# One convolution channel tile split between TensorE and VectorE, its sample products on GpSimd, and the last expert's outputs scaled and spread by halves

## The chip, the cores and the metric

The kernel runs on one core of a Trainium2 chip. The core has TensorE (PE, matrix products into PSUM banks), VectorE (DVE), ScalarE (ACT), GpSimd (POOL) and SyncE (SP, which issues most of the weight loads); they run side by side and wait for each other through semaphores. The metric is the device time of one execution in microseconds, as the median over several runs.

## The reference

One inference step of a two-layer trunk for 256 prompt tokens and 8 sample tokens, width 1024. Layer 0 mixes tokens with a gated MLP, layer 1 with a Conformer convolution; both layers have cross-attention over 256 memory tokens, layer 0 a dense SwiGLU and layer 1 a mixture of eight experts of which each token takes two. What the change touches, in the reference's own lines:

```python
def conformer_conv(h, buf, w_pw1, w_dw, b_dw, ln_g, ln_b, w_pw2):
    a, gate = jnp.split(h @ w_pw1, 2, axis=-1)
    c = a * jax.nn.sigmoid(gate)
    ext = jnp.concatenate([buf.astype(c.dtype), c], axis=1)
    y = causal_depthwise(ext, w_dw) + b_dw          # 31 taps per channel
    y = jax.nn.silu(layernorm(y, ln_g, ln_b))
    return y @ w_pw2, ext[:, -CONV_STATE:]

    k = (mn @ w_k).reshape(b, m, XATTN_HEADS, XATTN_HEAD_DIM)   # memory keys
    v = (mn @ w_v).reshape(b, m, XATTN_HEADS, XATTN_HEAD_DIM)   # memory values

    for e in range(N_EXPERTS):
        out = out + gates[..., e:e + 1] * swiglu(h, w_gate[e], w_up[e], w_down[e])
    return rmsnorm(h, norm_final), conv_new, v_rows
```

## The kernel before

Activations lie with channels on the 128 partitions, in eight channel tiles (`KT`), and 264 columns (256 prompt tokens and 8 sample tokens). Every weight comes in pieces of 1 MB (`PIECES`) into a ring of six `raw` buffers. ACT copies a piece into `whi`, DVE puts the rest `raw - whi` into `wlo` (both called the split), and PE makes three products for each tile. The split of piece n+3 stands on ACT and DVE behind the work that belongs to piece n. The order on each engine is written out by hand; there is no scheduler.

Stage `pw1` (8 pieces) gives the convolution's input `ce` (prompt) and `se` (samples) by way of `glu`. The stages `k1` and `v1` (4 pieces each) are the memory keys and values of layer 1. They need nothing of the convolution, and the convolution is laid into them. Tiles 0 to 4 are DVE's: `conv_units` lists their 155 taps, one `scalar_tensor_tensor` each (L1844), 20 of them already under `pw1` (`EARLY`), the others behind the pieces of `k1` and `v1`. Tiles 5 to 7 are PE's: for every tap ACT writes a diagonal matrix `diag` (L1333, eight buffers), PE multiplies it with the shifted `ce` (L752, two passes a tap, a share of the 93 taps behind each piece), and at the end of a tile ACT brings the sum with its bias to `cv` (L1338).

For the sample tokens DVE makes, between `k1` and `v1`, eight products over the taps (L1864), eight reductions (L1868) and eight bias additions (L1871). DVE also takes the keys out of the banks (L1527), while ACT takes the values (L1206). Before `k1` starts, ACT and DVE write the memory's rows into `xh` and `xl` (`memory_hi` L1169, `memory_lo` L1591), behind everything that belongs to the last piece of `pw1`.

After `v1` PE turns the keys (16 transposes, L709) and ACT stores them from the bank (`kst`, L1136). Then comes the layer norm: `ln_a1` sums `cv` over the channels (L701, 16 passes over eight tiles), DVE subtracts the mean and squares (L1601 to L1605), `ln_b1` sums the squares, and `pw2` follows.

The experts' pieces are four matmuls deep, three products each (L1054 to L1056). In the last expert, chunk 6 of the hidden row has to be multiplied (L2048), turned by PE, and split again (`h_hi` L1412, `h_lo` L2006) before the last two down pieces can run. Then ACT scales the output by the gate in two halves of 512 columns (`oeh`, L1448), DVE makes the rests (`oel`, L2078), PE spreads them to the tokens in six products (`SCATTER`, three token tiles by two halves, L1074 and L1075), DVE adds them to `ytok` (L2086), and ACT and DVE make the final norm row tile by row tile (`finish`, L1472, L1475, L2126, L2128).

Of the kernel before, what the change touches and what calls it, by code (L numbers as in the profile page):

```python
# [12 lines left out]
P = 128  # L13
# [29 lines left out]

PE_CONV = (5, 6, 7)
DIAGS = 8


def conv_units():


    out, at = [], {k: 0 for k in range(KT - len(PE_CONV))}
    for j in range(TAPS):
        for k in range(4):
            out.append((k, j))
        if j >= 3:
            out.append((4, j - 3))
    out += [(4, j) for j in range(TAPS - 3, TAPS)]
    return out
# [4 lines left out]

PE_UNITS = [(k, j) for k in PE_CONV for j in range(TAPS)]

# [72 lines left out]
ROWS = (P, P, TS)  # L138
SCATTER = ((0, 0), (0, 1), (1, 0), (1, 1), (2, 0), (2, 1))

# [4 lines left out]
for _name, _count in (  # L145
    [("vec", 1), ("mem_t", 4), ("x_t", 8), ("ws_t", 2), ("ws_0", 1), ("rms_mix0", 1), ("k_tok0", 4), ("ln_a0", 1), ("ln_b0", 1),
     ("v_smp", 2), ("v_tok", 4), ("mixed", 4)] + [(n + "0", c) for n, c in _ATT]
    + [("rms_ffn0", 1), ("rms_mix1", 1), ("state_t", 4), ("pconv", len(PE_CONV)), ("k_tok1", 4), ("ln_a1", 1), ("ln_b1", 1), ("c_tok", 4)]
    + [(n + "1", c) for n, c in _ATT] + [("ya", 3), ("route", 1), ("yb", 3), ("pos", 2)]
):  # L150
    AUX[_name] = _n
    _n += _count
# [42 lines left out]
def build_step(nc, ctx, a, out):  # L195
# [12 lines left out]
    def sem(name):  # L208
# [140 lines left out]
        sem(n) for n in ("gate_done", "af_done", "glu_done", "diag_done", "diag_used"))  # L349
    y_stored = sem("y_stored")  # L350
    fin_start, fin_sum, fin_root, fin_done = (sem(n) for n in ("fin_start", "fin_sum", "fin_root", "fin_done"))
# [142 lines left out]
    def _(pool):  # L494
# [70 lines left out]
        pool.dma_start(out["conv_s"][0, :, 0:STATE - 1, :], a["state_conv"][0, :, 1:STATE, :]).then_inc(stored, 16)  # L565

        store_memory(1, kst1)
        pool.wait_ge(*job_out("c_tok", 3))
# [82 lines left out]
    def _(pe):  # L651
# [93 lines left out]
        def conv_share(n):  # L745

            for k, j in pe_share(n - FIRST["k1"]):
                u = PE_UNITS.index((k, j))
                if j == 0:
                    conv_bank[k] = aux("pconv", PE_CONV.index(k))  # L750
                pe.wait_ge(diag_done, u + 1)
                mm = pe.matmul(conv_bank[k][:, 0:TP], diag[:, u % DIAGS, :], ce[:, k, j:j + TP], start=(j == 0),  # L752
                               stop=(j == TAPS - 1))
                mm.then_inc(aux_ready if j == TAPS - 1 else diag_used, 1)

        def memory(i, hi, lo, post=None):
            product(f"v{i}", 4, hi, lo, None, True, post=post)
            pe.wait_ge(*stage_out(f"k{i}", 4))
            for j in range(4):
                y = aux(f"k_tok{i}", j)  # L760
                m, half = j // 2, j % 2
                for kk in range(4):
                    mm = turn(y[:, kk * P:(kk + 1) * P], kT[:, 4 * half + kk, m * P:(m + 1) * P], P)
                mm.then_inc(aux_ready, 1)

        product("k0", 3, mh[:, :, :], ml[:, :, :], start=1)
        channel_sum("rms_mix0", sq, {0: [(sq_done, SQ["mix0"])]})
        memory(0, mh[:, :, :], ml[:, :, :])
        x_hi, x_lo = xh[:, :, :], xl[:, :, :]
# [125 lines left out]
        for j in range(4):  # L895
            y = aux("state_t", j)
            half, kq = j // 2, j % 2
            for kk in range(4):
                mm = turn(y[:, kk * 120:(kk + 1) * 120], st_in[:, half, (4 * kq + kk) * P:(4 * kq + kk + 1) * P], 4 * STATE)
            mm.then_inc(aux_ready, 1)  # L900
        product("k1", 4, xh[:, :, 0:MEM], xl[:, :, 0:MEM], (x_done, XW["mem1"]), post=conv_share)
        memory(1, xh[:, :, 0:MEM], xl[:, :, 0:MEM], post=conv_share)

        channel_sum("ln_a1", cv, {5: [(samples_done, 1), job_out("pconv", 0)], 6: [job_out("pconv", 1)],
                                  7: [job_out("pconv", 2)], 0: [(conv_done, 1)]}, (5, 6, 7, 0, 1, 2, 3, 4))
        channel_sum("ln_b1", sq, pairs(4))
# [157 lines left out]
        def last_expert(ps):  # L1064

            e = EXPERTS - 1
            for i, (de, p) in enumerate(LAST_TURN):
                piece(ps, e, i, de, p, e % 2, last=True)
            pe.wait_ge(oel_done, 2 * ps + 2)
            for j, dst in enumerate((XB, TB, ACC[0], ACC[1], G[1], U[1])):  # L1070
                tt, half = SCATTER[j]
                n_rows = TT[tt][1]
                cols = slice(half * 512, (half + 1) * 512)
                pe.matmul(dst[0:n_rows, :], st[:, tt * P:tt * P + n_rows], oeh[:, cols], start=True, stop=False)  # L1074
                pe.matmul(dst[0:n_rows, :], st[:, tt * P:tt * P + n_rows], oel[:, cols], start=False,  # L1075
                          stop=True).then_inc(sca_ready, 1)
# [32 lines left out]
    def _(act):  # L1109
# [212 lines left out]
        def diag_free(u):  # L1322

            q = u // TAPS
            return (aux_ready, AUX["pconv"] + q + 1) if u % TAPS == TAPS - 1 else (diag_used, u - q + 1)

        def diags(n):

            for k, j in pe_share(n - FIRST["k1"]):
                u = PE_UNITS.index((k, j))  # L1330
                if u >= DIAGS:
                    act.wait_ge(*diag_free(u - DIAGS))
                act.activation(diag[:, u % DIAGS, :], ident[:, :], ACT.Copy,  # L1333
                               scale=vecs[:, k, V_DW + j:V_DW + j + 1]).then_inc(diag_done, 1)
                if j == TAPS - 1:
                    q = PE_CONV.index(k)
                    act.wait_ge(aux_ready, AUX["pconv"] + q + 1)
                    act.activation(cv[:, k, 0:TP], job_bank("pconv", q)[:, 0:TP], ACT.Identity,  # L1338
                                   bias=vecs[:, k, V_BDW:V_BDW + 1]).then_inc(job_out("pconv", q)[0], 1)

        normed_pieces("pw1", 8, "mix1", glu_gate)
        act.wait_ge(piece_done, FIRST["k1"])
        memory_hi(1, xh)
        for j in range(4):
# [4 lines left out]
                           ACT.Copy).then_inc(job_out("state_t", j)[0], 1)  # L1349
        pieces("k1", 4, diags)  # L1350
        act.wait_ge(vm_out, 16)
# [62 lines left out]
        def piece(ps, e, i, de, p, slot, last=False):  # L1414
# [7 lines left out]
            if kind == "u" and half == 0 and not opens:  # L1422
                h_hi(ps, x, c - 1, 1 - side)
            if last and kind == "d" and c == CH - 2 and half == 1:
                h_hi(ps, x, CH - 1, (7 * xs + CH - 1) % 2)
# [13 lines left out]
        def last_expert(ps):  # L1439
# [5 lines left out]
            act.wait_ge(ot_free, 7 * ps + e + 1)  # L1445
            act.wait_ge(piece_done, place_no(ps, e, len(LAST_TURN)))
            for half in range(2):
                act.activation(oeh[:, half * 512:(half + 1) * 512], ACC[half][:, :], ACT.Copy, scale=gr[:, 0:1])\  # L1448
                    .then_inc(oeh_done, 1)
# [18 lines left out]
        def finish(added):  # L1468

            for tt, n_rows in enumerate(ROWS):  # L1470
                act.wait_ge(y_added, added + 2 * tt + 2)
                act.activation(junk[0:n_rows, tt, :], ytok[0:n_rows, tt, :], ACT.Square,  # L1472
# [21 lines left out]
    def _(dve):  # L1494
# [341 lines left out]
        def conv_part(first, last):  # L1836

            for k, j in CONV[first:last]:
# [3 lines left out]
                else:  # L1842
                    own.until(conv_done_at[k])
                    own(dve.scalar_tensor_tensor(out=cv[:, k, 0:TP], in0=ce[:, k, j:j + TP], scalar=w, in1=cv[:, k, 0:TP],  # L1844
                                                 op0=ALU.mult, op1=ALU.add))
                conv_done_at[k] = own.count

        def glu_post(n):
            glu(n)
            o = n - FIRST["pw1"]  # L1850
# [6 lines left out]
        normed_pieces("pw1", 8, "mix1", glu_post)  # L1857
        memory_lo(1, xh, xl, x_done)

        def samples_conv():  # L1860

            dve.wait_ge(*job_out("state_t", 3))
            for k in range(KT):
                own(dve.tensor_tensor(sq[:, k, 0:TS * TAPS].rearrange("p (s j) -> p s j", s=TS), se[:, k, :, :],  # L1864
                                      vecs[:, k:k + 1, V_DW:NV].to_broadcast([P, TS, TAPS]), ALU.mult))
            for k in range(KT):
                own.settle(KT - 1)
                own(dve.tensor_reduce(cv[:, k, TP:T], sq[:, k, 0:TS * TAPS].rearrange("p (s j) -> p s j", s=TS), AX.X, ALU.add))  # L1868
            for k in range(KT):
                own.settle(KT - 1)  # L1870
                own(dve.tensor_scalar(cv[:, k, TP:T], cv[:, k, TP:T], vecs[:, k, V_BDW:V_BDW + 1], None, ALU.add))  # L1871
            own.settle()
            dve.sem_inc(samples_done, 1)

        keys_out_of_banks = to_sbuf(kT, 0)

        def with_conv(n):
            if n < FIRST["v1"]:
                keys_out_of_banks(n)
            o, left = n - FIRST["k1"], len(CONV) - 5 * EARLY  # L1880
# [157 lines left out]
        def piece(ps, e, i, de, p, slot, last=False):  # L2038
# [6 lines left out]
            if kind == "u" and half == 1:  # L2045
                dve.wait_ge(silu_done, chunk(ps, x, c) + 1)
                dve.wait_ge(piece_done, place_no(ps, e, i) + 1)
                dve.tensor_tensor(hb[:, side, :], hb[:, side, :], U[side][:, :], ALU.mult).then_inc(h_done, 1)  # L2048
            if last and kind == "d" and c == CH - 2 and half == 1:
                h_lo(ps, x, CH - 1, (7 * xs + CH - 1) % 2)  # L2050
# [120 lines left out]
```

## Time and profile before

| | us |
|---|---|
| median of 3 runs | 1797.43 (1796.29 to 1797.89) |
| the profiled execution | 1795.65 |
| its span, first to last instruction | 1793.9 |
| PE busy in the span | 1707.6 (95%) |
| DVE busy | 1399.1 (78%) |
| ACT busy | 1114.1 (62%) |
| POOL busy | 82.0 (5%) |

Busy times are summed over stages that have different limits; a stage is read from its own stretch of the trace. PE's busy time counts matmuls whose ends are modelled. The granted clock is a share of TensorE's full 2.4 GHz; its lower level is 1.2 GHz. The convolution's stretch lies between 524 and 644 us, the last expert's end between 1761 us and the end.

### The profile page before, as it was taken

What the parts mean: (1) busy time and instruction counts of PE and PEld (TensorE: products, weight loads), DVE (VectorE), ACT (ScalarE), POOL (GpSimd) and SP (SyncE); (2) the same over time, 40 slices, a digit from 0 to 9 for tenths busy, and PEclk for the clock granted to TensorE, in tenths of its full rate; (3) what the DMA queues carried; (4) which work ended last, traced back from release to release, by engine and by line L of the source; (5) the groups of instructions that cost most, each with busy time, mean ns of one, the idle gap of its engine ahead of it and who ended that gap; (6) DMA issues with size and microseconds to landing.
All of it is one profiled execution on the core that took longest, in us unless ns stands there. A gap on an engine that the chain in (4) does not pass through costs nothing.

```text
span 1793.9 us, 23613 instructions
## 1 busy us (share of the span) xinstructions
PE 1707.6 (95%) x9582; PEld 1468.1 (82%) x9582; DVE 1399.1 (78%) x1635; ACT 1114.1 (62%) x1175; POOL 82.0 (5%) x86
## 2 busy tenths in 40 slices
PE   7998899999999989879999999999999999999996
PEld 6988669999998877578888888888888888888875
DVE  6566856664679868547888998888889989888896
ACT  4543745443444547536777777777777777777774
POOL 1000110000000011100001000000010000000000
PEclk9999999999999989879999999999999999999998
DMA  9645845556652357547999999999999999999992
GB/s 328 217 156 174 306 165 160 175 171 199 208 166 86 104 184 243 199 142 280 378 367 381 375 372 384 369 378 381 368 378 377 371 385 370 376 380 370 379 385 94
DMA packets 286375, 505.92 MB, mean 282 GB/s; under 512 B 8294, under 2 KB 100806, under 8 KB 285716
## 3 DMA queue, kind: packets, MB, share of 16 engines
q1 hardware_dynamic: 271904, 449.41, 71.1%
q0 software_dynamic: 13856, 54.75, 8.4%
q8 instruction: 78, 1.28, 0.3%
q10 hardware_dynamic: 500, 0.18, 0.0%
q14 instruction: 37, 0.30, 0.0%
HBM read 491.93 MB, written 13.33 MB: 282 GB/s over the span
## 4 chain that ended last, share of the span: by engine, by line
PE 90%; DVE 5%; ACT 3%; issue 1%; DMA 1%; ACTq 0%; DVEq 0%; POOLq 0%
PE bank L1054 17%; PE bank L1056 17%; PE bank L1055 16%; PE bank L685 9%; PE bank L686 9%; PE bank L687 9%; PE bank L709 3%; PE bank L752 2%; PE bank L701 2%; PE bank L872 1%; DVE kv L1712 1%; PE bank L864 1%; PE bank L815 1%; PE bank L678 1%; PE bank L680 1%
## 5 line engine op out<-in xcount | busy, mean ns | idle before, releaser
L1964 DVE TENSOR_TENSOR wlo<-raw,whi 128x2048 fp32r<-128x2048 f32 x333 | 761.9, 2289 | 109.1 <-ACT whi L1403 108.2
L1403 ACT ACTIVATE whi<-raw 128x2048 fp32r<-128x2048 f32 x333 | 638.4, 1917 | 209.9 <-PE bank L1056 209.9
L1054 PE MATMUL bank<-whi,xeh 128*128 128x512 f32 x896 | 360.5, 402 | 1.9 <-DVE wlo L1964 1.3
L1056 PE MATMUL bank<-whi,xel 128*128 128x512 f32 x896 | 352.1, 393 | 0.0
L1055 PE MATMUL bank<-wlo,xeh 128*128 128x512 f32 x896 | 348.5, 389 | 0.0
L685 PE MATMUL bank<-xh,whi 128*128 128x264 f32 (+1 forms) x1056 | 308.1, 292 | 19.0 <-DVE xl L1576 8.0
L1505 DVE TENSOR_TENSOR wlo<-raw,whi 128x2048 fp32r<-128x2048 f32 (+1 forms) x93 | 211.6, 2276 | 132.3 <-ACT whi L1122 131.9
L686 PE MATMUL bank<-xl,whi 128*128 128x264 f32 (+1 forms) x1056 | 302.4, 286 | 0.0
L687 PE MATMUL bank<-xh,wlo 128*128 128x264 f32 (+1 forms) x1056 | 302.1, 286 | 0.0
L1122 ACT ACTIVATE whi<-raw 128x2048 fp32r<-128x2048 f32 (+1 forms) x93 | 175.8, 1890 | 143.1 <-PE bank L687 142.0
L685 PEld LDWEIGHTS bank<-xh,whi 128*128 128x128 f32 x1056 | 202.1, 191 | 21.8 <-issue 17.3
L686 PEld LDWEIGHTS bank<-xl,whi 128*128 128x128 f32 x1056 | 202.6, 192 | 1.2 <-issue 1.0
L687 PEld LDWEIGHTS bank<-xh,wlo 128*128 128x128 f32 x1056 | 201.5, 191 | 0.0
L1056 PEld LDWEIGHTS bank<-whi,xel 128*128 128x128 f32 x896 | 168.5, 188 | 39.1
L1054 PEld LDWEIGHTS bank<-whi,xeh 128*128 128x128 f32 x896 | 168.9, 189 | 34.8 <-DVE wlo L1964 2.9
L1055 PEld LDWEIGHTS bank<-wlo,xeh 128*128 128x128 f32 x896 | 168.9, 189 | 34.3
L1054 PE MATMUL bank<-whi,hTh 128*128 128x512 f32 x448 | 177.3, 396 | 1.9 <-DVE hTl L2006 1.9
L1056 PE MATMUL bank<-whi,hTl 128*128 128x512 f32 x448 | 176.3, 394 | 0.0
L1055 PE MATMUL bank<-wlo,hTh 128*128 128x512 f32 x448 | 174.7, 390 | 0.0
L1054 PEld LDWEIGHTS bank<-whi,hTh 128*128 128x128 f32 x448 | 84.6, 189 | 20.0 <-DVE wlo L1964 2.3
L1056 PEld LDWEIGHTS bank<-whi,hTl 128*128 128x128 f32 x448 | 84.5, 189 | 19.7
L1055 PEld LDWEIGHTS bank<-wlo,hTh 128*128 128x128 f32 x448 | 84.4, 188 | 18.8
(323 smaller groups left out, 1879.0 us busy)
## 6 DMA issues: line engine op xcount, KB each, us to landing
raw<-in_moe_w_gate SPq DMA_DIRECT2D x112, 1024.0 KB, 6.2
raw<-in_moe_w_up SPq DMA_DIRECT2D x112, 1024.0 KB, 6.6
raw<-in_moe_w_down SPq DMA_DIRECT2D x112, 1024.0 KB, 6.7
kv<-in_cache_mem_k POOLq DMA_DIRECT2D x16, 1024.0 KB, 7.2
raw<-in_b_w_pw SPq DMA_DIRECT2D x12, 1024.0 KB, 5.3
raw<-in_ffn_w_gate SPq DMA_DIRECT2D x11, 1024.0 KB, 5.3
raw<-in_ffn_w_up SPq DMA_DIRECT2D x11, 1024.0 KB, 5.3
raw<-in_w_xk SPq DMA_DIRECT2D x8, 1024.0 KB, 8.7
```

The costliest lines, as they stand in the source:

```text
L685: pe.matmul(y, w_hi[:, cols], x_hi, start=first, stop=False)
L686: pe.matmul(y, w_hi[:, cols], x_lo, start=False, stop=False)
L687: mm = pe.matmul(y, w_lo[:, cols], x_hi, start=False, stop=last)
L701: mm = pe.matmul(y[:, 0:T], ones[:, :], src[:, k, :], start=(k == order[0]), stop=(k == order[-1]))
L709: return pe.transpose(dst, src, ident[0:rows_, 0:rows_])
L1054: pe.matmul(y[:, :], x_hi, w_hi, start=starts, stop=False)
L1055: pe.matmul(y[:, :], x_hi, w_lo, start=False, stop=False)
L1056: mm = pe.matmul(y[:, :], x_lo, w_hi, start=False, stop=stops)
L1122: act.activation(whi[:, n % SPLIT, 0:w], raw[:, n % RAW, 0:w], ACT.Copy).then_inc(hi_done, 1)
L1403: act.activation(whi[:, n % SPLIT, :], raw[:, n % RAW, :], ACT.Copy).then_inc(hi_done, 1)
L1505: dve.tensor_tensor(wlo[:, n % SPLIT, 0:w], raw[:, n % RAW, 0:w], whi[:, n % SPLIT, 0:w].bitcast(F32), ALU.subtract).then_inc(lo_done, 1)
L1964: dve.tensor_tensor(wlo[:, n % SPLIT, :], raw[:, n % RAW, :], whi[:, n % SPLIT, :].bitcast(F32), ALU.subtract).then_inc(lo_done, 1)
```

## The change

The core of it: tile 5 of the convolution keeps 11 taps on PE, and DVE adds the other 20 after ACT has brought PE's sum to `cv`. The products for the samples go to POOL; the bias of all eight tiles is one addition. The keys are taken out of the banks by ACT, ahead of the diagonals of the same piece. `memory_hi` and `memory_lo` go ahead of the last `glu`; PE waits for `glu` by a wait of its own. The keys are turned behind `ln_a1`, which takes the tiles in the order 6, 7, 0 to 5. In the last expert, chunk 6 is turned and split one piece earlier, the first output half is scaled after the next-to-last piece, the spreading goes half by half, and `finish` starts a row tile when its second half is added.

```diff
 PE_CONV = (5, 6, 7)
+SHARED = 11
+PE_TAPS = {5: SHARED, 6: TAPS, 7: TAPS}
...
-    out, at = [], {k: 0 for k in range(KT - len(PE_CONV))}
+    out = []
     for j in range(TAPS):
         for k in range(4):
             out.append((k, j))
         if j >= 3:
             out.append((4, j - 3))
-    out += [(4, j) for j in range(TAPS - 3, TAPS)]
+        if j >= SHARED + 5:
+            out.append((5, j - 5))
+    for j in range(TAPS - 5, TAPS):
+        if j >= TAPS - 3:
+            out.append((4, j))
+        out.append((5, j))
...
-PE_UNITS = [(k, j) for k in PE_CONV for j in range(TAPS)]
+PE_UNITS = [(k, j) for k in PE_CONV for j in range(PE_TAPS[k])]
-SCATTER = ((0, 0), (0, 1), (1, 0), (1, 1), (2, 0), (2, 1))
+SCATTER = ((0, 0), (1, 0), (2, 0), (0, 1), (1, 1), (2, 1))
...
@@ gpsimd, ahead of store_memory(1, kst1)
+        pool.wait_ge(*job_out("state_t", 3))
+        pool.wait_ge(glu_done, KT)
+        for k in range(KT):
+            pool.tensor_tensor(sq[:, k, 0:TS * TAPS].rearrange("p (s j) -> p s j", s=TS), se[:, k, :, :],
+                               vecs[:, k:k + 1, V_DW:NV].to_broadcast([P, TS, TAPS]), ALU.mult).then_inc(taps_done, 1)
...
@@ tensor
                 if j == 0:
+                    pe.wait_ge(glu_done, KT)
                     conv_bank[k] = aux("pconv", PE_CONV.index(k))
...
-        memory(1, xh[:, :, 0:MEM], xl[:, :, 0:MEM], post=conv_share)
-        channel_sum("ln_a1", cv, {5: [(samples_done, 1), job_out("pconv", 0)], 6: [job_out("pconv", 1)],
-                                  7: [job_out("pconv", 2)], 0: [(conv_done, 1)]}, (5, 6, 7, 0, 1, 2, 3, 4))
+        product("v1", 4, xh[:, :, 0:MEM], xl[:, :, 0:MEM], None, True, post=conv_share)
+        channel_sum("ln_a1", cv, {6: [(samples_done, 1), job_out("pconv", 1)], 7: [job_out("pconv", 2)],
+                                  0: [(conv_done, 1)]}, (6, 7, 0, 1, 2, 3, 4, 5))
+        keys_turned(1)
...
-            pe.wait_ge(oel_done, 2 * ps + 2)
             for j, dst in enumerate((XB, TB, ACC[0], ACC[1], G[1], U[1])):
                 tt, half = SCATTER[j]
+                if tt == 0:
+                    pe.wait_ge(oel_done, 2 * ps + half + 1)
...
@@ scalar
-        normed_pieces("pw1", 8, "mix1", glu_gate)
-        act.wait_ge(piece_done, FIRST["k1"])
-        memory_hi(1, xh)
+        def memory_first(n):
+            if n == FIRST["k1"] - 1:
+                act.wait_ge(piece_done, FIRST["k1"])
+                memory_hi(1, xh)
+            glu_gate(n)
+        normed_pieces("pw1", 8, "mix1", memory_first)
...
-        pieces("k1", 4, diags)
+        def keys_post(n):
+            for o in range(2):
+                act.wait_ge(*tile_ready(n, o))
+                act.activation(kT[:, PIECES[n][3] // P + o, :], piece_bank(n, o)[:, 0:MEM], ACT.Copy).then_inc(tile_out(n, o)[0], 1)
+            diags(n)
+        pieces("k1", 4, keys_post)
...
@@ tensor, scalar and vector, the last expert's piece
-            if last and kind == "d" and c == CH - 2 and half == 1:
+            if last and kind == "d" and c == CH - 2 and half == 0:
...
-            act.wait_ge(piece_done, place_no(ps, e, len(LAST_TURN)))
             for half in range(2):
+                act.wait_ge(piece_done, place_no(ps, e, len(LAST_TURN)) - 1 + half)
                 act.activation(oeh[:, half * 512:(half + 1) * 512], ACC[half][:, :], ACT.Copy, scale=gr[:, 0:1])\
...
-                act.wait_ge(y_added, added + 2 * tt + 2)
+                act.wait_ge(y_added, added + 4 + tt)
...
@@ vector
                 else:
-                    own.until(conv_done_at[k])
+                    if k in conv_done_at:
+                        own.until(conv_done_at[k])
+                    else:
+                        dve.wait_ge(*job_out("pconv", PE_CONV.index(k)))
...
         def glu_post(n):
+            if n == FIRST["k1"] - 1:
+                memory_lo(1, xh, xl, x_done)
             glu(n)
...
-            dve.wait_ge(*job_out("state_t", 3))
             for k in range(KT):
-                own(dve.tensor_tensor(sq[:, k, 0:TS * TAPS].rearrange("p (s j) -> p s j", s=TS), se[:, k, :, :],
-                                      vecs[:, k:k + 1, V_DW:NV].to_broadcast([P, TS, TAPS]), ALU.mult))
-            for k in range(KT):
-                own.settle(KT - 1)
+                dve.wait_ge(taps_done, k + 1)
                 own(dve.tensor_reduce(cv[:, k, TP:T], sq[:, k, 0:TS * TAPS].rearrange("p (s j) -> p s j", s=TS), AX.X, ALU.add))
-            for k in range(KT):
-                own.settle(KT - 1)
-                own(dve.tensor_scalar(cv[:, k, TP:T], cv[:, k, TP:T], vecs[:, k, V_BDW:V_BDW + 1], None, ALU.add))
+            own.settle()
+            own(dve.tensor_tensor(cv[:, :, TP:T], cv[:, :, TP:T], vecs[:, :, V_BDW:V_BDW + 1].to_broadcast([P, KT, TS]), ALU.add))
...
-            if n < FIRST["v1"]:
-                keys_out_of_banks(n)
```

## Rows read from the trace of the kernel before

**Rows 1.** Busy time by stretch: each engine's us (instructions), clock, DMA share, GB/s.

```profile
530.06:537.36 7.30, 7.30 (x49) 7.30 (x50) 3.05 (x8) 3.67 (x11) 0.00 (x0) 0.77 0.48 146
575.26:623.77 48.51, 44.52 (x289) 40.77 (x288) 44.77 (x102) 22.65 (x59) 0.77 (x1) 1.00 0.32 109
1761.50:1776.60 15.10, 13.20 (x52) 10.06 (x50) 7.23 (x5) 5.81 (x5) 0.00 (x0) 0.89 0.00 0
```

**Rows 2.** Timeline of PE, convolution: start, us, line, tiles, count, idle before and releaser.

```profile
530.06 0.36 PE L685 MATMUL bank<-xh,whi 128*128 128x256 f32 x1 [4.04 <-DVE xl L1591]
537.36 4.91 PE L752 MATMUL bank<-ce,diag 128*128 128x256 f32 x22
...
575.26 0.47 PE L678 MATMUL bank<-whi,xh 128*128 128x256 f32 x1
582.05 1.13 PE L752 MATMUL bank<-ce,diag 128*128 128x256 f32 x4 [0.76 <-ACT diag L1333]
...
596.90 3.26 PE L752 MATMUL bank<-ce,diag 128*128 128x256 f32 x14 [0.94 <-ACT diag L1333]
...
626.78 3.83 PE L701 MATMUL bank<-cv,ones 128*128 128x264 f32 x16 [1.10 <-ACT kst L1136]
633.34 5.27 PE L701 MATMUL bank<-sq,ones 128*128 128x264 f32 x16 [2.73 <-DVE sq L1605]
```

**Rows 3.** Timeline of ACT where `pw1` ends.

```profile
524.48 1.91 ACT L1122 ACTIVATE whi<-raw 128x2048 fp32r<-128x2048 f32 x1 [3.17 <-PE bank L687]
526.30 3.29 ACT L1169 ACTIVATE xh<-memT,vecs 128x256 fp32r<-128x256 f32 x8
```

**Rows 4.** Timeline of DVE, from `memory_lo` to the layer norm.

```profile
529.43 3.25 DVE L1591 SCALAR_TENSOR_TENSOR xl<-memT,vecs,xh 128x256 fp32r<-128x256 f32 x8
...
579.74 2.69 DVE L1864 TENSOR_TENSOR sq<-se,vecs 128x248 f32<-128x248 f32 x8
582.36 2.62 DVE L1868 TENSOR_REDUCE cv<-sq 128x8 f32<-128x248 f32 x8
...
592.94 2.28 DVE L1505 TENSOR_TENSOR wlo<-raw,whi 128x2048 fp32r<-128x2048 f32 x1
595.14 6.81 DVE L1844 SCALAR_TENSOR_TENSOR cv<-ce,vecs,cv 128x256 f32<-128x256 f32 x17
...
613.78 7.19 DVE L1844 SCALAR_TENSOR_TENSOR cv<-ce,vecs,cv 128x256 f32<-128x256 f32 x17
...
630.64 0.43 DVE L1597 TENSOR_SCALAR stat<-bank 128x264 f32<-128x264 f32 x1 [2.08 <-PE bank L701]
```

**Rows 5.** Timeline of POOL, two stretches: its operations nearest to the new ones.

```profile
28.97 2.04 POOL L508 TENSOR_SCALAR_AFFINE_SELECT wsT<-wsT 128x1024 f32<-128x1024 f32 x1 [12.19 <-ACT wsT L1136]
...
472.75 0.30 POOL L560 MEMSET ce<- 128x240 f32 x1 [216.36 <-PE bank L687]
```

**Rows 6.** Timeline of DVE beside the first of these.

```profile
30.05 3.11 DVE L1505 TENSOR_TENSOR wlo<-raw,whi 128x2048 fp32r<-128x2048 f32 x1
```

**Rows 7.** Timeline of PE, the last expert's next-to-last piece.

```profile
1769.25 0.50 PE L1054 MATMUL bank<-whi,hTh 128*128 128x512 f32 x1 [1.89 <-DVE hTl L2006]
```

**Rows 8.** Timeline of ACT, from the last expert's outputs to the end.

```profile
1776.70 1.26 ACT L1448 ACTIVATE oeh<-bank,gr 128x512 fp32r<-128x512 f32 x2 [8.53 <-PE bank L1056]
1781.04 1.06 ACT L1472 ACTIVATE junk<-ytok 128x1024 f32<-128x1024 f32 x1 [3.07 <-DVE ytok L2086]
...
1785.41 0.29 ACT L1475 ACTIVATE small<-small 8x1 f32<-8x1 f32 x1
```

**Rows 9.** Timeline of DVE in the last expert and to the end.

```profile
1762.95 0.68 DVE L2048 TENSOR_TENSOR hb<-hb,bank 128x512 f32<-128x512 f32 x1
...
1777.42 1.41 DVE L2078 SCALAR_TENSOR_TENSOR oel<-bank,gr,oeh 128x512 fp32r<-128x512 f32 x2 [8.32 <-ACT oeh L1448]
1779.72 2.05 DVE L2086 TENSOR_TENSOR ytok<-ytok,bank 128x512 f32<-128x512 f32 x3 [0.89 <-PE bank L1075]
...
1787.20 1.27 DVE L2128 SCALAR_TENSOR_TENSOR yo<-ytok,small,grow 8x1024 f32<-8x1024 f32 x1
```

More of the change, by code:

```diff
@@ L147 @@
      ("v_smp", 2), ("v_tok", 4), ("mixed", 4)] + [(n + "0", c) for n, c in _ATT]
-    + [("rms_ffn0", 1), ("rms_mix1", 1), ("state_t", 4), ("pconv", len(PE_CONV)), ("k_tok1", 4), ("ln_a1", 1), ("ln_b1", 1), ("c_tok", 4)]
+    + [("rms_ffn0", 1), ("rms_mix1", 1), ("state_t", 4), ("pconv", len(PE_CONV)), ("ln_a1", 1), ("k_tok1", 4), ("ln_b1", 1), ("c_tok", 4)]
     + [(n + "1", c) for n, c in _ATT] + [("ya", 3), ("route", 1), ("yb", 3), ("pos", 2)]
@@ L349, in build_step @@
         sem(n) for n in ("gate_done", "af_done", "glu_done", "diag_done", "diag_used"))
-    y_stored = sem("y_stored")
+    y_stored, taps_done = sem("y_stored"), sem("taps_done")
     fin_start, fin_sum, fin_root, fin_done = (sem(n) for n in ("fin_start", "fin_sum", "fin_root", "fin_done"))
@@ L752, in conv_share, with keys_turned @@
                 mm = pe.matmul(conv_bank[k][:, 0:TP], diag[:, u % DIAGS, :], ce[:, k, j:j + TP], start=(j == 0),
[L753 to L757, printed above, removed]
+                               stop=(j == PE_TAPS[k] - 1))
+                mm.then_inc(aux_ready if j == PE_TAPS[k] - 1 else diag_used, 1)
+        def keys_turned(i):
             pe.wait_ge(*stage_out(f"k{i}", 4))
@@ L767, in _ @@
         channel_sum("rms_mix0", sq, {0: [(sq_done, SQ["mix0"])]})
-        memory(0, mh[:, :, :], ml[:, :, :])
+        product("v0", 4, mh[:, :, :], ml[:, :, :], None, True)
+        keys_turned(0)
         x_hi, x_lo = xh[:, :, :], xl[:, :, :]
@@ L1322, in diag_free @@
         def diag_free(u):
-            q = u // TAPS
-            return (aux_ready, AUX["pconv"] + q + 1) if u % TAPS == TAPS - 1 else (diag_used, u - q + 1)
+            k, j = PE_UNITS[u]
+            q = PE_CONV.index(k)
+            return (aux_ready, AUX["pconv"] + q + 1) if j == PE_TAPS[k] - 1 else (diag_used, u - q + 1)
         def diags(n):
@@ L1334, in diags @@
                                scale=vecs[:, k, V_DW + j:V_DW + j + 1]).then_inc(diag_done, 1)
-                if j == TAPS - 1:
+                if j == PE_TAPS[k] - 1:
                     q = PE_CONV.index(k)
@@ L1857, in _ @@
         normed_pieces("pw1", 8, "mix1", glu_post)
-        memory_lo(1, xh, xl, x_done)
         def samples_conv():
-            dve.wait_ge(*job_out("state_t", 3))
             for k in range(KT):
-                own(dve.tensor_tensor(sq[:, k, 0:TS * TAPS].rearrange("p (s j) -> p s j", s=TS), se[:, k, :, :],
-                                      vecs[:, k:k + 1, V_DW:NV].to_broadcast([P, TS, TAPS]), ALU.mult))
-            for k in range(KT):
-                own.settle(KT - 1)
+                dve.wait_ge(taps_done, k + 1)
                 own(dve.tensor_reduce(cv[:, k, TP:T], sq[:, k, 0:TS * TAPS].rearrange("p (s j) -> p s j", s=TS), AX.X, ALU.add))
-            for k in range(KT):
-                own.settle(KT - 1)
-                own(dve.tensor_scalar(cv[:, k, TP:T], cv[:, k, TP:T], vecs[:, k, V_BDW:V_BDW + 1], None, ALU.add))
+            own.settle()
+            own(dve.tensor_tensor(cv[:, :, TP:T], cv[:, :, TP:T], vecs[:, :, V_BDW:V_BDW + 1].to_broadcast([P, KT, TS]), ALU.add))
             own.settle()
             dve.sem_inc(samples_done, 1)
-        keys_out_of_banks = to_sbuf(kT, 0)
         def with_conv(n):
-            if n < FIRST["v1"]:
-                keys_out_of_banks(n)
             o, left = n - FIRST["k1"], len(CONV) - 5 * EARLY
@@ L2048, in piece @@
                 dve.tensor_tensor(hb[:, side, :], hb[:, side, :], U[side][:, :], ALU.mult).then_inc(h_done, 1)
-            if last and kind == "d" and c == CH - 2 and half == 1:
+            if last and kind == "d" and c == CH - 2 and half == 0:
                 h_lo(ps, x, CH - 1, (7 * xs + CH - 1) % 2)
```

## The prediction

> **What bounds the kernel now.** I read the stretches first. Over the whole span PE is busy 95%, but the change touches two places only, and each has a limit of its own. In the second half of the convolution, the second stretch of [rows 1], PE is busy 44.5 of 48.5 us and DVE 44.8: both are nearly full, so work that is shifted from one to the other is worth at most the difference. Then I read each engine's timeline there. PE arrives at `k1` at 526.02 and waits 4.04 us for `memory_lo` [rows 2]; after that pause the granted clock averages 0.77, the first stretch of [rows 1], so part of the first piece runs at the lower of the two levels. In `v1`, product and gap of a piece take 6.79 us (575.26 to 582.05), 0.76 us of it waiting for the first diagonal; the 22 passes of 11 taps take about 4.75, or 0.43 a tap [rows 2]. PE sets the end: the layer norm's first sum starts at 626.78, behind the turned keys, and DVE takes it up at 630.64, idle for 2.08 us before [rows 2, 4]. In the last expert PE stands 1.89 us before the piece at 1769.25, and the clock of that stretch, the third, is 0.89 [rows 1, 7]. Behind it, everything to the end is a chain of ACT, DVE and PE.
>
> **The start of `k1`.** ACT's split at 524.48 and its eight copies at 526.30 change places, so the first `xh` tile is there at about 525.0 instead of 526.8 [rows 3]. DVE's eight subtractions come ahead of the last `glu`, four taps and a split, and follow ACT tile by tile: PE can start at about 526.0, when it is free, and has no pause of 4.04 us. DVE's whole sequence, which ended at 529.43 + 3.25 = 532.7 [rows 4], ends about 1 us later, at 533.7, since it now waits for ACT's first tile.
>
> **PE's lane.** It gives up 20 of 93 taps. `k1` pieces now behave as `v1` pieces do, because ACT takes the keys out ahead of the diagonals: 8 x 6.79 + 73 x 0.43 + two restarts of 0.94 at a tile's end [rows 2] = 54.3 + 31.4 + 1.9. From 526.0 that is 613.6, and some 0.7 more until ACT has the last sum: 614.3. The new wait on `glu` is due at 531.8, where `glu` is over by about 530; behind it on PE stand the taps, and their cover is 1.8 us.
>
> **DVE's lane.** It gets 20 taps, so 155 are left for `k1` and `v1`. It gives up the copies of the keys, whose waits tied it to PE, the sample products (2.69 us, [rows 4]) and seven small additions. From 533.7: 155 taps at 6.81/17 = 0.40, 62.0; seven splits at 2.20 (592.94 to 595.14), 15.4; the reductions, 2.62, and one addition, 0.4; dependent taps at the end, 0.4 (7.19 against 6.81) [rows 4]. Sum 80.8, so 614.5. The splits have slack: each asks for ACT's half, which follows PE's products 1.6 us or more earlier. Tile 5's first DVE tap comes some 30 us after PE's eleventh. So the two lanes would end together, with DVE as the limit.
>
> **The sample products on POOL.** The trace of before has no two-input operation on POOL. Its nearest rows: a memset of 240 columns, which reads nothing, takes 0.30 us; a select over 1024 columns takes 2.04 [rows 5]. Between these ends I take 0.6, twice the memset, which has the same width, for the second stream; eight are 2.4, 4.8 or 16.3 us. POOL starts them at about 531.5, the results are due at 573, and behind them on POOL's queue stand the stores of values and keys and the cache loads, due from about 610 on; that much is hidden. What isn't: while the select ran, from 28.97 to 31.01, DVE's subtraction at 30.05, with both inputs in SBUF, took 3.11 us [rows 5, 6] instead of 2.28 [rows 4]. It lost 0.83 of the 0.96 us for which both ran. All that DVE does in the new `k1` has two inputs in SBUF. So I take 0.83/0.96 of 4.8, 4.1 us, as lost on DVE; the ends are nothing (POOL finds gaps) and all of 16.3. If POOL instead gets no turn until DVE runs out of taps at 573, DVE waits 4.8 and saves the shade of its reductions: some 2.5.
>
> The Trainium skill, in "GPSIMD Engine Reference", section 8 "Key points", says that POOL shares its SBUF interfaces with DVE and contends with DVE instructions that have two SBUF inputs; the stretched subtraction agrees. Section 3.1 there, "Elementwise — side-by-side cycle accounting", gives 4497 ns on POOL for a two-input addition of 2048 columns against 2293 on DVE, a rule that speaks against this move; no row of before shows it. Scaled to 248 columns that is an estimate of 0.54 us, and with it the loss would be 3.8 instead of 4.1.
>
> **The layer norm.** DVE ends at 614.5 + 4.1 = 618.6. Tiles 6 and 7 are summed before that; 12 of 16 passes follow, 2.9 us at 3.83 for 16. PE has then waited over 4 us, and after 2.73 us of waiting the same 16 passes took 5.27 [rows 2], so I add 12/16 of the difference, 1.1. The first sum ends at 622.6 instead of 630.6: 8.0 gained. The keys, now turned behind it, fill PE's pause of 2.73 us while DVE subtracts; the second sum then depends on DVE's squares, and of the 1.4 us that the lower clock cost there I count 0.6. The changed order of banks costs nothing: the bank that the last turned keys need is read by DVE 0.43 us after the first sum. The rest up to the last expert moves as a whole.
>
> **The last expert.** Chunk 6 is turned before its hidden row is due: the row is finished at 1763.63 [rows 9], while PE is through with the piece before where that third stretch begins, at about 1761.5; it now stands there for 2.1 us, with some 0.3 to fill again. In exchange the 1.89 us pause goes, with 0.2 to fill. The clock will fall once as before. ACT and DVE split the last piece after that, 1.4 us before PE wants it. Together a loss of 0.3. At the end, with T the last product (1776.6 before): the first half is scaled under the last piece; the second goes T + 0.1 to T + 0.7 on ACT and, by 1.41/2, until T + 1.5 on DVE [rows 8, 9]. The first three spread products run under that. Six additions at 0.68 follow without the wait for PE that put the first at T + 3.1: the fourth is done at T + 4.3, the sixth at T + 5.6. ACT's squares and roots, 1781.04 to 1785.70 or 4.66 us, start at T + 4.35 (before: T + 4.44), as they now need a row's second half; the last root comes at T + 9.0 and the last row ends at T + 10.5 instead of 1788.47 = T + 11.9 [rows 8, 9]. So -1.35 + 0.3, about 1.0 gained.
>
> **Sum.** 8.0 + 0.6 + 1.0 = 9.6 us. The profiled execution took 1795.65, its span 1793.9; it would take 1786.0. It lies 1.8 under the median of the runs, so I forecast 1797.43 - 9.6 = 1787.8.
>
> **The rivals.**
> - **POOL costs DVE nothing.** For it: in the only row where both meet, DVE's narrow copy stood in front, which may have given POOL its turn. Then DVE ends at 614.5, the sum at full clock at 617.5: 13.1 + 0.6 + 1.0, time 1782.7.
> - **POOL costs twice that.** An operation of about 1 us that shuts DVE out wholly takes 8 us: 5.6 gained, 1791.8. For it: the weights are read by a repeating pattern, which the memset hasn't.
> - **POOL starves, and is slow.** If it gets its turn only when DVE stands at the first reduction, at 573, nothing hides it. At 2.0 us an operation, the select's time, DVE ends 14 us later, at 628.5, and all is as before. Each further 0.1 us costs 0.8; at 2.6 the time is 1802, slower. Against it: the select has four times the columns, and part of its time may itself be waiting.
> - **ACT gets late with diagonals.** Its queue for a `k1` piece has two copies more. If the gap before the taps is 1.5 us instead of 0.76, PE ends at 619.6 and sets the end: 1 us less gain, 1788.8. Against it: `v1` has the same two copies and shows 0.76.
> - **The last expert loses.** If the new pause brings the lower clock down on two pieces, some 1.7 us more are lost: 1789.5.
>
> **How the numbers follow.** Forecast, with POOL taking 2.5 to 5.5 us: 55 in 100, by itself 1786 to 1790. Nothing lost to POOL: 17. Up to twice: 12. ACT or the last expert: 6. POOL near 2 us and starved, no change: 6. Slower: 4. The range 1782 to 1792.5 leaves out the last two and the edges. A difference under 0.2% (3.6 us) can hardly be told from none. Faster 0.90, same 0.06, slower 0.04.
>
> **What would show it.** Right: `k1`'s first matmul near 526 without a pause; taps of 0.40 us on DVE, stretched only while POOL multiplies (532 to 545); PE idle for some 4 us before the first sum, which ends near 622; the last scaled row ending 10.5 us after the last product. Wrong: POOL's products near 573, or a PE lane that ends after DVE's.

## The result, and the profile after

The changed kernel takes 1781.18 us (1778.59 to 1782.50, 4 runs) against 1797.24 for the one before: ratio 0.9908, 95% interval 0.9896 to 0.9919. That is 16.1 us faster, where 9.6 were forecast, and 0.8 us below the forecast's range. Measured again later beside the kernel before, it took 1780.71 against 1798.64, ratio 0.9903 (0.9886 to 0.9920). The profiled execution took 1780.19, its span 1778.5.

Stretches that no edit touches differ between executions: `pw1` ends at 524.22 us before and at 525.29 after, and between 523.75 and 527.77 in the runs below. So points of the convolution are given here as us after `pw1`'s last product (the start of the state's turning on PE), and the last expert by its own stretch.

The timeline of PE around `k1`'s start and the layer norm, in the changed kernel (L722 is the turning, L766 the taps, L714 the channel sums):

```profile
525.29 1.80 PE L722 MATMUL bank<-ident,st_in 120*128 120x120 f32 x16
526.86 0.37 PE L698 MATMUL bank<-xh,whi 128*128 128x256 f32 x1
...
533.70 4.12 PE L766 MATMUL bank<-ce,diag 128*128 128x256 f32 x18 [0.85 <-ACT diag L1349]
...
610.22 4.59 PE L766 MATMUL bank<-ce,diag 128*128 128x256 f32 x20 [0.76 <-ACT diag L1349]
614.64 1.44 PE L714 MATMUL bank<-cv,ones 128*128 128x264 f32 x4
618.22 2.94 PE L714 MATMUL bank<-cv,ones 128*128 128x264 f32 x12 [2.15 <-DVEq L1910]
...
623.90 4.57 PE L714 MATMUL bank<-sq,ones 128*128 128x264 f32 x16 [0.99 <-DVE sq L1632]
```

The pause of 4.04 us in [rows 2] is gone: `k1` starts 1.57 us after `pw1` instead of 5.84. PE ends its taps, sums tiles 6 and 7, and waits 2.15 us for DVE's last taps. The same stretch on DVE, and POOL's eight products in it:

```profile
534.59 10.94 DVE L1874 SCALAR_TENSOR_TENSOR cv<-ce,vecs,cv 128x256 f32<-128x256 f32 x19
545.46 2.27 DVE L1532 TENSOR_TENSOR wlo<-raw,whi 128x2048 fp32r<-128x2048 f32 x1
547.66 7.60 DVE L1874 SCALAR_TENSOR_TENSOR cv<-ce,vecs,cv 128x256 f32<-128x256 f32 x19
...
609.86 8.25 DVE L1874 SCALAR_TENSOR_TENSOR cv<-ce,vecs,cv 128x256 f32<-128x256 f32 x20
618.26 2.29 DVE L1532 TENSOR_TENSOR wlo<-raw,whi 128x2048 fp32r<-128x2048 f32 x1
621.20 0.43 DVE L1624 TENSOR_SCALAR stat<-bank 128x264 f32<-128x264 f32 x1 [0.65 <-PE bank L714]
```

```profile
532.51 8.38 POOL L577 TENSOR_TENSOR sq<-se,vecs 128x248 f32<-128x248 f32 x8 [56.56 <-ACT se L1367]
```

Nineteen taps took 10.94 us in the first stretch and 7.60 in the second. Only in the first did POOL multiply (until 540.89). The taps end 92.8 us after `pw1`, and DVE takes up the first sum at 95.9 (621.20 - 525.29) instead of 106.4 [rows 4].

In the last expert, ACT in the changed kernel, from the split of the next-to-last weight piece:

```profile
1751.85 1.92 ACT L1430 ACTIVATE whi<-raw 128x2048 fp32r<-128x2048 f32 x1 [0.83 <-PE bank L1070]
1754.97 0.60 ACT L1439 ACTIVATE hTh<-bank 128x512 fp32r<-128x512 f32 x1 [1.21 <-PE bank L722]
1755.47 1.91 ACT L1430 ACTIVATE whi<-raw 128x2048 fp32r<-128x2048 f32 x1
1760.55 0.69 ACT L1475 ACTIVATE oeh<-bank,gr 128x512 fp32r<-128x512 f32 x1 [1.66 <-PE bank L1070]
1763.21 0.69 ACT L1475 ACTIVATE oeh<-bank,gr 128x512 fp32r<-128x512 f32 x1 [1.98 <-PE bank L1070]
1767.10 1.06 ACT L1499 ACTIVATE junk<-ytok 128x1024 f32<-128x1024 f32 x1 [3.19 <-DVE ytok L2108]
...
1771.01 0.29 ACT L1502 ACTIVATE small<-small 8x1 f32<-8x1 f32 x1
```

The hidden chunk (`hTh`) now goes ahead of the last weight piece instead of behind it. The busy table of the last four pieces, with PE's clock behind the five engines:

```profile
1751.60:1763.20 11.60, 11.60 (x54) 9.60 (x53) 8.23 (x6) 6.49 (x6) 0.00 (x0) 1.00 0.01 1
```

PE has no pause in it, and the granted clock is full, where [rows 1] shows 13.20 busy of 15.10 us at 0.89. From the first of the four pieces' products to the last it is 11.59 us instead of 15.34. The end on DVE:

```profile
1764.60 3.65 DVE L2108 TENSOR_TENSOR ytok<-ytok,bank 128x512 f32<-128x512 f32 x6
...
1771.67 1.27 DVE L2150 SCALAR_TENSOR_TENSOR yo<-ytok,small,grow 8x1024 f32<-8x1024 f32 x1
```

The last product ends at 1763.18, the last row at 1772.94: 9.76 us, against 11.88 before [rows 9]. The three places sum to 17.1 us: 11.2 from the end of `pw1` to where ACT takes up its root behind the second sum (103.21 us after `pw1` instead of 114.43), 3.75 in the last four pieces and 2.12 at the end. The spans differ by 15.4, as the untouched stretches of this execution were 1.7 longer.

### The profile page after: what moved, and what is told of

Read it like the earlier page. It is cut to its first block, busy times and chain, and to the rows that moved or that the text cites. A ratio compares the mean times of both kernels' runs of the same rounds, so it can differ in the third digit from the quotient of the medians.

```text
span 1778.5 us, 23527 instructions
## 1 busy us (share of the span) xinstructions
PE 1696.1 (95%) x9542; PEld 1458.2 (82%) x9542; DVE 1403.3 (79%) x1632; ACT 1110.5 (62%) x1163; POOL 90.6 (5%) x94
## 4 chain that ended last, share of the span: by engine, by line
PE 87%; DVE 9%; ACT 2%; issue 1%; DMA 1%; ACTq 0%; DVEq 0%; POOLq 0%
PE bank L1068 17%; PE bank L1070 17%; PE bank L1069 17%; PE bank L698 8%; PE bank L699 8%; PE bank L700 8%; DVE cv L1874 4%; PE bank L722 3%; DVE wlo L1532 1%; PE bank L714 1%; PE bank L829 1%; PE bank L886 1%; PE bank L878 1%; DVE kv L1739 1%; DVE wlo L1986 1%
```

## The experiments

Each kernel was timed against the kernel before on the same chip; the changed kernel's 1781 is their yardstick, and the stage's points in the trace are the sharper one.

**The order of the last two splits, undone.** In the changed kernel, on ACT and DVE:

```diff
-            if last and kind == "d" and c == CH - 2 and half == 0:
+            if last and kind == "d" and c == CH - 2 and half == 1:
```

> The changed kernel with one edit undone: ACT's and DVE's split of the last hidden chunk stands behind the split of the last weight piece again. Theory: that order alone made the pause of 1.89 us and the low clock behind it; four pieces take 15.3 us instead of 11.6 from the first of them to the last product, the pause and a granted clock near 0.89 are back, and the kernel takes 3.7 us more than the changed one, some 1785. Rival: the stretch got faster because the kernel arrives in it in another state; then it stays near 11.6 us and the time near 1781.

Measured: 1784.63 us, ratio to before 0.9921 (0.9902 to 0.9940). The four pieces take 15.33 us, 3.74 more, at a granted clock of 0.89; the end of DVE's taps and the first sum are where the changed kernel has them (92.77 and 95.85). Its ACT has the old order:

```profile
1755.55 1.92 ACT L1430 ACTIVATE whi<-raw 128x2048 fp32r<-128x2048 f32 x1 [0.83 <-PE bank L1070]
1757.37 0.58 ACT L1439 ACTIVATE hTh<-bank 128x512 fp32r<-128x512 f32 x1
```

The chunk, turned long before, stands behind a copy of 1.92 us that itself waited for PE.

This run shows something more, far from its edit: in `k1`, behind waits of 0.76 and 0.94 us that the changed kernel has too, the granted clock fell, and 14 passes that take 3.26 us in the changed kernel took longer:

```profile
548.83 4.95 PE L766 MATMUL bank<-ce,diag 128*128 128x256 f32 x14 [0.94 <-ACT diag L1349]
```

PE's lane ends 1.7 us later by it, and the first sum doesn't move: DVE is the limit.

**The same order alone, in the kernel before** (the inverse edit).

> The kernel before with that one edit alone. Theory: the pause of 1.89 us goes, the four pieces take 11.6 us instead of 15.3, and the time falls by 3.7 us to some 1793.5. Rival: no change, 1797.

Measured: 1794.03, ratio 0.9981 (0.9970 to 0.9991); the four pieces take 11.60 us and their clock is full:

```profile
1760.50:1776.00 15.50, 15.34 (x70) 12.27 (x68) 10.78 (x7) 8.66 (x9) 0.00 (x0) 1.00 0.02 6
```

So two lines, on two engines that PE doesn't wait for anywhere else in these pieces, are worth 3.7 us: half the pause, half the lower clock that followed it. The rival falls.

**The sample products back on DVE.** POOL's loop is removed, DVE makes the eight products ahead of its reductions.

> The changed kernel with the eight sample products back on DVE, in front of its reductions. Theory: POOL's products cost DVE 3.3 us of its taps, and on DVE they cost 2.7; the first 19 taps of k1 take 7.6 us instead of 10.9, and the end of the taps comes 0.6 us earlier than in the changed kernel: no difference that the time can show (some 1780.5). Rival: the 3.3 us lie in something else that goes on there; then the 19 taps still take near 10.9, and the products come on top: 2.7 us slower, some 1784.

Measured: 1777.09, ratio 0.9881 (0.9861 to 0.9901). The first 19 taps take 7.60 us, the taps end at 92.07 instead of 92.82 and the first sum at 95.15 instead of 95.91. That is near the 0.6 us expected, and the rival falls. The time's other 3 us can't be laid to it: `pw1`'s end and the stretch from the second sum to the last expert, which the edit doesn't touch, were 0.3 and 1.9 us shorter in its profiled execution.

**The products made twice on POOL.**

```diff
-        for k in range(KT):
+        for k in list(range(KT)) * 2:
+            own.settle()
...
```

(`taps_done` is counted up after the last.)

> The changed kernel with POOL making its eight products twice, each waiting for the one before. Theory: while POOL multiplies, DVE's two-input operations are held, some 0.4 us a product; sixteen products hold up DVE by 6.7 us instead of 3.3, and the taps and the kernel end 3.3 us later than in the changed one, some 1784.5. Rival: the loss is not POOL's; the taps end where they do now, some 1781.

Measured: 1786.66, ratio 0.9932 (0.9909 to 0.9955). DVE's first 19 taps:

```profile
535.15 14.23 DVE L1877 SCALAR_TENSOR_TENSOR cv<-ce,vecs,cv 128x256 f32<-128x256 f32 x19
```

6.63 us over 7.60 for sixteen products, 3.34 for eight: 0.41 us each. The taps end at 96.08, 3.3 us later as expected. The loss is POOL's. The time rose by 5.5 us, not 3.3, and the first sum is taken up at 101.88, 6.0 later: PE now waited longer for DVE's last taps, and the twelve passes that took 2.94 us ran at the lower level (granted clock 0.50):

```profile
622.04 5.65 PE L717 MATMUL bank<-cv,ones 128*128 128x264 f32 x12 [5.41 <-DVEq L1913]
```

**Tile 5 wholly on PE** (`SHARED = 31`).

> The changed kernel with tile 5 wholly on PE (31 taps there, none on DVE), all else as changed. Theory: PE's lane ends 20 x 0.42 = 8.4 us later and DVE's 8.0 earlier, so PE sets the end of the stage at about 623.5 on the changed kernel's time axis instead of DVE at 618.1, with 16 passes to follow in part: the first sum ends 4 to 6 us later than 621.2, the kernel takes some 1785.5. Rival (the start of k1 and the other edits made all of the gain, and the shared tile none): no change, 1781.

Measured: 1788.35, ratio 0.9947 (0.9929 to 0.9965). ACT takes PE's last sum at 98.2 instead of 89.6, and DVE starts the layer norm at 102.75, 6.8 us later, more than the 4 to 6 expected. Some 0.6 of it is DVE's split before it, which also waits for ACT and ends after PE's sum (626.75):

```profile
625.15 2.29 DVE L1533 TENSOR_TENSOR wlo<-raw,whi 128x2048 fp32r<-128x2048 f32 x1 [5.32 <-ACT whi L1138]
627.36 0.43 DVE L1625 TENSOR_SCALAR stat<-bank 128x264 f32<-128x264 f32 x1
```

The shared tile is worth 6.8 us here.

**The memory's rows behind the last `glu` again.**

> The changed kernel with the memory's rows written behind the last glu again. Theory: PE's pause of 4 us at the start of k1 is back and the low clock after it, PE's lane ends 5.5 us later than 614.8, at 620.3, behind DVE's 618.1, which ends about 1 us earlier: the kernel takes 1 to 3 us more, 1782 to 1784. Rival (the start is worth what PE gains there, 5.5 us): 1786.5.

Measured: 1788.39, ratio 0.9939 (0.9920 to 0.9958). The first sum is taken up at 101.48, 5.6 us later. I expected the kernel to take 1 to 3 us more; the rival's 5.5 came out, perhaps in part by chance. PE's lane ends 7.4 us later: 4.3 are the late start, 1.4 the lower clock behind it, and 1.7 a second fall of the clock, the one that the first run above had without this edit:

```profile
552.92 4.95 PE L766 MATMUL bank<-ce,diag 128*128 128x256 f32 x14 [0.94 <-ACT diag L1349]
```

What the first sum loses without that fall no run shows. Nor does DVE run free of PE, as I had expected: its splits now wait for ACT's, which wait for PE:

```profile
534.53 7.61 DVE L1876 SCALAR_TENSOR_TENSOR cv<-ce,vecs,cv 128x256 f32<-128x256 f32 x19
544.29 2.40 DVE L1534 TENSOR_TENSOR wlo<-raw,whi 128x2048 fp32r<-128x2048 f32 x1 [2.15 <-ACT whi L1137]
546.62 9.27 DVE L1876 SCALAR_TENSOR_TENSOR cv<-ce,vecs,cv 128x256 f32<-128x256 f32 x19
...
625.42 2.29 DVE L1534 TENSOR_TENSOR wlo<-raw,whi 128x2048 fp32r<-128x2048 f32 x1 [2.95 <-ACT whi L1137]
```

The 1.6 us of slack that the prediction gave the splits are used up when PE starts 4.3 us late. This run showed something else: POOL asks for its first product in the middle of a row of short operations, and the first 19 taps aren't slowed. Its POOL: the first product, the second, and six from the second on:

```profile
533.41 9.25 POOL L577 TENSOR_TENSOR sq<-se,vecs 128x248 f32<-128x248 f32 x1 [56.58 <-ACT se L1369]
542.63 0.66 POOL L577 TENSOR_TENSOR sq<-se,vecs 128x248 f32<-128x248 f32 x1
542.63 6.22 POOL L577 TENSOR_TENSOR sq<-se,vecs 128x248 f32<-128x248 f32 x6
```

The first product stands for 9.25 us, until DVE pauses; in the pause, products follow each other every 0.63 us.

**The outputs scaled whole.** `SCATTER`, the waits of ACT and PE, and `finish` as before.

> The changed kernel with the last expert's outputs scaled whole, spread and finished as before. Theory: from the last product to the last scaled row 11.9 us instead of 9.8, so 2.1 us more, some 1783. Rival: the chain of squares and roots hides the halves; 1781.

Measured: 1783.91, ratio 0.9914 (0.9885 to 0.9943). From the last product to the last row 11.88 us instead of 9.76: the 2.1 expected. Its runs spread over 10 us; it is the trace that shows it.

**The keys turned in front of the first sum.**

> The changed kernel with the keys turned in front of the first sum again. Theory: PE stands idle there for some 3 us waiting for DVE's taps, so that the turning (1.9 us) fits in for the most part, and only the second sum finds PE idle and slow: 0.5 to 1.5 us more, some 1782. Rival: the turning stays on the path as in the kernel before, 3 us more, 1784.

Measured: 1781.75, ratio 0.9908 (0.9891 to 0.9925). The first sum is taken up 0.4 us later, the second's root comes 1.1 later, within the 0.5 to 1.5 expected. PE's two sums are those of before again, the second slow behind a pause (5.34 us for 16 passes against 4.57):

```profile
616.16 3.83 PE L714 MATMUL bank<-cv,ones 128*128 128x264 f32 x16 [1.11 <-ACT kst L1151]
622.73 5.34 PE L714 MATMUL bank<-sq,ones 128*128 128x264 f32 x16 [2.73 <-DVE sq L1632]
```

**POOL asks in the middle of the taps.** One wait more on POOL, for DVE's fourth tap of `k1`:

```diff
         pool.wait_ge(glu_done, KT)
+        pool.wait_ge(dve_own, 75)
```

> The changed kernel, but POOL starts its products only when DVE is through with the fourth tap of k1's first stretch, so that it asks for its turn in the middle of the taps. First theory (POOL gets a turn only behind a long operation or in a pause of DVE, and then they take turns): the first stretch stays at 7.6 us for 19 taps, POOL's first product ends after the split that follows, and the second stretch takes 10.5 to 10.9 us. Second theory (they take turns as soon as POOL asks): the first stretch takes 10.9 again and the second 7.6. The end of the taps is the same in both, 92.8 us after pw1.

Measured in one execution: 1780.40. DVE, two stretches of 19 taps, and POOL:

```profile
534.96 7.60 DVE L1875 SCALAR_TENSOR_TENSOR cv<-ce,vecs,cv 128x256 f32<-128x256 f32 x19
544.68 10.91 DVE L1875 SCALAR_TENSOR_TENSOR cv<-ce,vecs,cv 128x256 f32<-128x256 f32 x19
```

```profile
536.81 8.48 POOL L578 TENSOR_TENSOR sq<-se,vecs 128x248 f32<-128x248 f32 x1 [60.47 <-DVE cv L1875]
545.25 0.84 POOL L578 TENSOR_TENSOR sq<-se,vecs 128x248 f32<-128x248 f32 x1
```

The first theory holds in all its parts. POOL's first product waits through fourteen taps and the split behind them, and ends at 545.3; then products and taps alternate, 0.81 us a pair. The taps end at 92.78, as before the edit.

**A version that sums earlier.** The sample products on DVE; DVE reports tiles 0 to 3 while it is at the last taps of 4 and 5; the sum's order is 6, 0 to 3, 7, 4, 5; the last split goes behind the mean's subtraction.

```diff
-        channel_sum("ln_a1", cv, {6: [(samples_done, 1), job_out("pconv", 1)], 7: [job_out("pconv", 2)],
-                                  0: [(conv_done, 1)]}, (6, 7, 0, 1, 2, 3, 4, 5))
+        channel_sum("ln_a1", cv, {6: [(samples_done, 1), job_out("pconv", 1)], 0: [(conv_done, 1)],
+                                  7: [job_out("pconv", 2)], 4: [(conv_done, 2)]}, (6, 0, 1, 2, 3, 7, 4, 5))
...
                 conv_done_at[k] = own.count
+                if (k, j) == (4, TAPS - 4):
+                    own.until(conv_done_at[3])
+                    dve.sem_inc(conv_done, 1)
...
-        pieces("v1", 4, with_conv, tail=finish_conv)
+        pieces("v1", 3, with_conv)
+        with_conv(FIRST["v1"] + 3)
+        finish_conv()
         layer_norm_a("ln_a1", cv)
+        split(FIRST["v1"] + 3 + SPLIT)
```

> The changed kernel with the sample products on DVE, the sum over tiles 0 to 3 begun while DVE is at the last taps of tiles 4 and 5, tile 7 taken after them, and the last split moved behind the mean's subtraction. By the traces: PE's taps end 89.4 us after pw1's last piece and its 16 passes take 3.8, so the first sum ends at 93.4 after pw1 instead of 95.9: 2.4 us less than the changed kernel, some 1778.5. Rival: the split, now on the way to the second sum, gives it back; 1780.5.

Measured: 1778.23 (1775.32 to 1780.68), ratio 0.9890 (0.9872 to 0.9908), beside the changed kernel's 1780.71 (1777.62 to 1781.44), measured with it. The first sum is taken up at 93.38, 2.5 us earlier, and the second's root comes 2.5 earlier (100.68): nothing is given back. PE sums without a pause:

```profile
612.20 4.59 PE L761 MATMUL bank<-ce,diag 128*128 128x256 f32 x20 [0.76 <-ACT diag L1344]
616.62 3.95 PE L709 MATMUL bank<-cv,ones 128*128 128x264 f32 x16
```

The medians agree with 2.5 us, but the two kernels' runs overlap; it is the trace that shows it.

**The changed kernel again**, beside the last one.

> The changed kernel once more, beside the two others of this job: 1781, 16 us under the kernel before.

Measured: 1780.71; its points are the first profile's to 0.1 us (92.79, 95.87, 103.17, 11.59, 9.77).

## Why the prediction was wrong

**The step that failed is "Chunk 6 is turned before its hidden row is due".** I read the edit of the last expert as one on three engines: the section on the change says that the chunk is turned and split one piece earlier, and heads that hunk "tensor, scalar and vector". The diff has it on scalar and vector only. PE turns the chunk where it did, 2.75 us after the first product of the four pieces (1761.25 before, 1751.59 after):

```profile
1764.00 0.60 PE L709 MATMUL bank<-ident,hb 128*128 128x128 f32 x4
```

```profile
1754.34 0.60 PE L722 MATMUL bank<-ident,hb 128*128 128x128 f32 x4
```

So PE stands nowhere longer, and what moves is only the split of the chunk, past the split of the last weight piece. I counted a loss of 0.3 us where the runs show a gain of 3.7, undone and alone: the pause of 1.89 us with its refilling, and the clock that fell behind it. In the kernel before, products behind the pause start 0.43 us apart, and later ones 0.23:

```profile
1770.40 0.63 PE L1054 MATMUL bank<-whi,hTh 128*128 128x512 f32 x1
1770.83 0.63 PE L1055 MATMUL bank<-wlo,hTh 128*128 128x512 f32 x1
...
1773.67 0.39 PE L1054 MATMUL bank<-whi,hTh 128*128 128x512 f32 x1
1773.90 0.39 PE L1055 MATMUL bank<-wlo,hTh 128*128 128x512 f32 x1
```

The three places gave 17.1 us where 9.6 were forecast. That one step is 4.0 of the missing 7.5; with 3.7 for -0.3 the forecast would have been 1783.8, and a range of the same width around it would have held.

**The outputs by halves** were mis-sized: 1.35 forecast, 2.12 measured. I had the additions at 0.68 us, but without waits six take 3.65; and ACT's chain of squares and roots at 4.66, as it stood in [rows 8], but that held waits for DVE's additions. Without them it takes 4.2 (1767.10 to 1771.30).

**DVE's loss to POOL** was the open price: 4.1 forecast, 3.34 measured. That DVE loses time for every product was right, and the doubled products show it. The product by itself takes 0.63 to 0.66 us, where I took 0.6; that was a choice between 0.30 and 2.04, and that it came so near is luck. What I had wrong was how much of it DVE loses: I applied 86% from one stretched subtraction, and in turn with the taps it is 0.41 us. The Trainium skill's rule that the two contend agrees with these 0.41 us ("GPSIMD Engine Reference", section 8 "Key points"). My estimate of 0.54 us a product, from section 3.1 of that page of the Trainium skill ("Elementwise — side-by-side cycle accounting"), is 0.1 us under the row. That elementwise work belongs on DVE, which the same section of the Trainium skill gives as the rule, the runs bear out: 2.69 us on DVE against 3.34 lost to POOL. But it is a matter of 0.7 us, and in this stage alone. The rival "POOL starves" had half of the mechanism: inside a row of taps POOL got no turn, but the splits between the rows ended the wait.

**The lower clock before the first sum** (1.1 us) didn't come. DVE's taps ended 1.6 us earlier than forecast, so the pause that is left behind tiles 6 and 7 was 2.15 us and not over 4, and the twelve passes took 2.94 at full clock. With the products doubled the pause was 5.41, and the lower clock came.

**Right were** the lanes. DVE's first tap was forecast 9.5 us after `pw1` and came at 9.3; without POOL, DVE's lane was 80.8 forecast and 80.2 measured (534.59 to 618.11 less 3.34). PE's taps were to reach `cv` at 614.3 - 524.2 = 90.1 and did at 90.0. DVE is the limit, and PE waits for it. The stage was forecast at 8.6 us and gave 11.2; of the difference 0.8 is POOL's, 0.9 the clock's and the sum's, 0.8 DVE's lane without POOL and its earlier start, the rest 0.1. The rival "POOL costs DVE nothing" had nearly the measured time, but for a wrong reason: POOL did cost 3.3 us.

How the stage's gain splits up can't be had from single edits: up to the first sum it is 10.5 us, and undoing the shared tile alone costs 6.8 of them, undoing the early memory rows alone 5.6 (with the second fall of the clock in it). Either makes PE the limit again: its last sum is then taken at 98.2 and 97.0, and DVE's taps end at 95.2 and 96.3.

## What to carry to other kernels

An engine with slack still sets the time by the order of its queue: before costing an edit, find in the diff on which engines it stands, since a small split behind a large one on ACT and DVE cost 3.7 us here, about half of it as clock. When two engines share a stage, work out both lanes to the end, with what hands over between them; moving work then pays only until the other lane is as long, and a sum over parts can start on the finished ones. Work moved to POOL wasn't free for DVE here, whose operations read two inputs from SBUF: it cost 0.41 us a product, and nothing only where the product met a pause of DVE.

## What the runs showed of the hardware

In these runs POOL and DVE took turns only once POOL had had one. In a row of DVE operations of 0.40 us each with two SBUF inputs, a product of POOL that asked in their middle ended only 8.5 us later (fourteen taps and the split behind them) and 9.3 us later (in DVE's pause), and the row lost nothing (7.60 and 7.61 us for 19 taps). Behind a subtraction of 2.3 us POOL got a turn, and from then on each tap with its product took 0.81 us until POOL was through. In DVE's pause a product took 0.66 us. What decides at the end of the long operation was not tried.

Like waits of PE differ in what follows. After 1.89 us [rows 7] the granted clock fell to the lower level for eight products (0.43 us instead of 0.23); after 2.15 before the first sum of the changed kernel it did not; after 5.41 with the products doubled it did. The same waits of 0.76 and 0.94 us in `k1` were followed by full clock in the changed kernel (14 passes in 3.26 us) and by a granted clock of 0.63 in two of its variants (4.95 us). So PE's points in a single execution can move by 1.7 us where nothing was edited.
